# An expert stage with ten landing buffers, and small and big expert jobs interleaved piece by piece

## What was changed

The expert stage gets four landing buffers more (`raw2`), where `x_hi` and `x_lo` of the dense part lay, so the ring has ten (`RING`). The order of work becomes: two big jobs alone (`single`), then three pairs, each of one big and one small job (`pair`). In a pair the weight pieces alternate, two of the big job and two of the small one, and TensorE works through them in that order, unit by unit. The small job has buffers of its own for the rest: gather through `PJ[0]` into `xs`, gate and up products in the first 256 columns of `SB[0]` and `SB[1]` (the big job's in `PJ[0]` and `PJ[1]`, in every unit), result in `OB`, and a scatter of its own (`scatter_small`) in plain float32 from `ys` and `puts`, after that of the big job. All loops over jobs but that for overflow are unrolled. The arithmetic of a piece and the number of pieces stay. Cut diff; the "@@" lines name the engine:

```diff
-JOB_RANK = [0, 1, 4, 2, 5, 3, 6, 7]
-EARLY = NRAW + HI_AHEAD // 2
+JOB_RANK = [0, 4, 5, 1, 6, 2, 7, 3]
+SINGLES = BIGS - SMALLS
+PAIR = 2 * JOB
+PAIR0 = SINGLES * JOB
+OVER0 = PAIR0 + SMALLS * PAIR
+RING = NRAW + 4
...
+            raw2 = sb("raw2", [P, RING - NRAW, COLS], scope=moe)
+            sg = sb("sg", [P, 512], scope=moe)
...
+        def big_at(b, p):
+
+            if b < SINGLES:
+                return JOB * b + p
+            return PAIR0 + PAIR * (b - SINGLES) + 4 * (p // 2) + p % 2
+
+        def small_at(t, p):
+
+            return PAIR0 + PAIR * t + 4 * (p // 2) + 2 + p % 2
+
+        def expert_slot(at):
+
+            i = at % RING
+            return raw[:, i, :] if i < NRAW else raw2[:, i - NRAW, :]
+
+        def expert_half(at, half):
+
+            return expert_slot(at)[:, HCOLS * half:HCOLS * half + HCOLS].rearrange("p (k c) -> p k c", k=4)
+
+        def landing(at):
+
+            return (at // RING + 1 + (MOE0 // NRAW if at % RING < NRAW else 0)) * 16
...
-            def big_loads(b, e, q0, q1, after_small=None):
-
-                for q, (kind, n, half) in list(enumerate(job_order()))[q0:q1]:
-                    if q < NRAW and after_small is not None:
-                        sp.wait_ge(piece_used, after_small * JOB + (JOB - NRAW + q + 1))
-                    else:
-                        sp.wait_ge(lo_done, b * HJOB + 2 * (MOE0 + q - NRAW + 1))
-                    expert_piece(q % NRAW, expert_source(e, kind, n, half))
...
+            def wait_free(at):
+
+                before = at - RING
+                if at < NRAW:
+                    sp.wait_ge(lo_done, 2 * (MOE0 + at - NRAW + 1))
+                    return
+                if at < RING:
+                    sp.wait_ge(xt_psum, 4)
+                    return
+                if before < PAIR0:
+                    sp.wait_ge(lo_done, 2 * (MOE0 + before + 1))
+                    return
+                t, place = divmod(before - PAIR0, PAIR)
+                p = 2 * (place // 4) + place % 2
+                if place % 4 < 2:
+                    sp.wait_ge(lo_done, 2 * (MOE0 + PAIR0 + JOB * t + p + 1))
+                else:
+                    sp.wait_ge(piece_used, JOB * t + p + 1)
+
+            def expert_piece(at, e, p):
+                kind, n, half = job_order()[p]
+                wait_free(at)
+                sp.dma_start(expert_slot(at), expert_source(e, kind, n, half)).then_inc(landed[at % RING], 16)
+
+            def single_loads(b, e):
+                for p in range(JOB):
+                    expert_piece(big_at(b, p), e, p)
+
+            def pair_loads(t, big_e, small_e):
+                for k in range(0, JOB, 2):
+                    for p in (k, k + 1):
+                        expert_piece(big_at(SINGLES + t, p), big_e, p)
+                    for p in (k, k + 1):
+                        expert_piece(small_at(t, p), small_e, p)
+
+            single_loads(0, 0)
             sp.wait_ge(table_ready, 1)
-            with sp.Fori(0, SMALLS) as t:
-                big_loads(t, expert(t * 2), EARLY, JOB)
-                small_loads(t, t, expert(t * 2 + 1))
-                big_loads(t + 1, expert(t * 2 + 2), 0, EARLY, after_small=t)
-            big_loads(SMALLS, expert(2 * SMALLS), EARLY, JOB)
-            big_loads(SMALLS + 1, expert(2 * SMALLS + 1), 0, JOB)
+            single_loads(1, expert(1))
+            for t in range(SMALLS):
+                pair_loads(t, expert(SINGLES + 2 * t), expert(SINGLES + 2 * t + 1))
...
@@ ScalarE @@
+            def pair(t):
+
+                b = SINGLES + t
+                q = 0
+
+                def used(count=1):
+
+                    nonlocal q
+                    for _ in range(count):
+                        i = q + HI_AHEAD
+                        if i < HJOB:
+                            split_expert(b, i)
+                        elif t < SMALLS - 1:
+                            split_expert(b + 1, i - HJOB)
+                        q += 1
+
+                def hs_part(n):
+                    act.wait_ge(small_psum, t * UNITS + (n + 1))
                     act.activation(hs, TP[0][:, 0:256], ACT.Copy).then_inc(small_hT, 1)
 
                 for n in range(UNITS):
+                    used(2)
                     if n:
-                        hT_part(n - 1)
-                    if n == 2:
-                        put_part(J)
+                        hT_part(b, n - 1)
+
+                    act.wait_ge(half_used, b * HJOB + 2 * (6 * n if n else 2))
+                    act.wait_ge(hm_done, b * UNITS + (n + 1))
+                    act.activation(sg[:, :], PJ[0][:, :], ACT.Silu).then_inc(silu_done, 1)
+                    used()
+                    if n:
+                        hs_part(n - 1)
+                    used()
+
                     act.wait_ge(piece_used, t * JOB + (6 * n if n else 2))
+                    if t or n:
+                        act.wait_ge(small_hm, t * UNITS + n)
+                    act.activation(sgs, SB[0][:, 0:256], ACT.Silu).then_inc(small_silu, 1)
...
@@ TensorE @@
+            def scatter_small(t, r):
+
+                if r == 0:
+                    pe.wait_ge(ys_done, t + 1)
+                    pe.wait_ge(puts_done, t + 1)
+                    pe.wait_ge(sc_add, 4 * (SINGLES + t) + 4)
+                else:
+                    pe.wait_ge(ss_add, 2 * t + 1)
+                for i in range(2):
+                    for m in range(2):
+                        rows = slice(SLOTS * m, SLOTS * m + SLOTS)
+                        c = P * (2 * r + i)
+                        ins = pe.matmul(TP[1 + m][:, 256 * i:256 * i + 256], ys[rows, c:c + P], puts[rows, :],
+                                        start=True, stop=True)
+                        if i == 1:
+                            ins.then_inc(ss_psum, 1)
+
...
+                pe.wait_ge(xg_lo_done, b + 1)
+                pe.wait_ge(xs_done, t + 1)
                 for n in range(UNITS):
-                    G, U = PJ if n % 2 == 0 else SB
-                    if n >= 2:
-                        pe.wait_ge(small_hm, t * UNITS + (n - 1))
-                    up_piece(G, 0)
+                    q = up_first(n)
+                    pe.wait_ge(silu_done, b * UNITS + (n + 1))
+                    up_half(b, q, PJ[0][:, :], 0)
                     if n:
-                        turn_hidden(n - 1)
+                        if t or n > 1:
+                            pe.wait_ge(small_hT, t * UNITS + (n - 1))
+                        turn_hidden(b, n - 1)
+                    else:
+                        scatter(b - 1, 0, TP[1])
+                        scatter(b - 1, 1, TP[2])
+                    up_half(b, q + 2, PJ[0][:, :], 1)
+                    if t or n:
+                        pe.wait_ge(small_silu, t * UNITS + n)
+                    small_up(SB[0], q // 2, 0)
+                    if n:
+                        small_turn(n - 1)
+                    small_up(SB[0], q // 2 + 1, 1)
+                    if n == 0:
+                        scatter(b - 1, 2, TP[1])
+                        scatter(b - 1, 3, TP[2])
                     if n == 1:
-                        scatter(J, 1)
-                    if n == 2:
-                        pe.wait_ge(sc_add, J * 4 + 5)
-                        put_transpose(J)
-                    up_piece(G, 1)
-                    if n == 1:
-                        scatter(J, 2)
-                    up_piece(U, 0)
-                    if n == 1:
-                        scatter(J, 3)
-                    up_piece(U, 1)
-                    if n == 0:
-                        scatter(J, 0)
+                        if t:
+                            pe.wait_ge(ys_done, t)
+                        put_transpose(True)
+                    pe.wait_ge(hm_done, b * UNITS + (n + 1))
+                    up_half(b, q + 4, PJ[1][:, :], 0)
+                    up_half(b, q + 6, PJ[1][:, :], 1)
+                    if n == 0 and t:
+                        scatter_small(t - 1, 0)
+                    if t or n:
+                        pe.wait_ge(small_hm, t * UNITS + n)
+                    small_up(SB[1], q // 2 + 2, 0)
+                    small_up(SB[1], q // 2 + 3, 1)
+                    if n == 0 and t:
+                        scatter_small(t - 1, 1)
                     if n:
-                        down_piece(n - 1, 0)
+                        if n == 1:
+                            pe.wait_ge(sc_add, 4 * b)
+                            if t:
+                                pe.wait_ge(ss_add, 2 * t)
+                        down_half(b, n - 1, 0)
+                        down_half(b, n - 1, 1)
                         if n == UNITS - 1:
-                            turn_hidden(n)
-                        down_piece(n - 1, 1)
-                gather(J + 1)
-                down_piece(UNITS - 1, 0)
-                down_piece(UNITS - 1, 1)
-
-            def put_transpose_over(s):
-                for tt in range(2):
```

(231 more changed lines are left out.)

381 lines of the change are left out of this document (179 added, 202 removed).

## The computation

```python
def swiglu(h, wg, wu, wd):
    return (jax.nn.silu(h @ wg) * (h @ wu)) @ wd

def moe_ffn(h, router, wg, wu, wd):        # 8 experts, hidden width 3584
    logits = jnp.einsum('bld,de->ble', h, router).astype(jnp.float32)
    top_v, top_i = lax.top_k(logits, TOP_K)
    w = jax.nn.softmax(top_v, axis=-1)
    comb = jnp.sum(jax.nn.one_hot(top_i, N_EXPERTS, dtype=jnp.float32) * w[..., None], axis=-2)
    y = jnp.zeros_like(h)
    for e in range(N_EXPERTS):
        y = y + comb[..., e:e + 1] * swiglu(h, wg[e], wu[e], wd[e])
    return y
```

## Where the time went without the edit

| | |
|---|---|
| median of 3 runs | 1675.1 us (1674.68 to 1675.81) |
| profiled execution | 1673.67 us, span 1671.8 us |
| TensorE (PE) busy | 1581.5 us, 95% of the span |
| VectorE (DVE) busy | 1058.3 us, 63% |
| ScalarE (ACT) busy | 839.1 us, 50% |
| DMA | 450.68 MB, mean 270 GB/s |
| chain that ended last | PE 80%, DMA 12%, DVE 4%, issue 2%, ACT 1% |

### One profiled run, no edit

The page is one execution under the profiler, slowest core; times in us unless marked ns, Lnnn a source line. Parts: engine busy times, 40 slices in busy tenths (PEclk is TensorE's granted clock), DMA queues, the critical chain, the costliest instruction groups (busy, mean ns, idle before and its releaser), DMA issues.

```text
span 1671.8 us, 26628 instructions
## 1 busy us (share of the span) xinstructions
PE 1581.5 (95%) x10040; PEld 1301.4 (78%) x10040; DVE 1058.3 (63%) x1635; ACT 839.1 (50%) x1200; POOL 1.6 (0%) x10
## 2 busy tenths in 40 slices
PE   8999999999999999799998999988999989999995
PEld 7988899999999889688743788634887536888884
DVE  6668666665476767799510899203996107998984
ACT  5236654444442665377400677103775006777772
POOL 0000000000000000000000000000000000000000
PEclk9999999999999999799999999999999999999998
DMA  8423344445443334299799999799997999998980
GB/s 333 152 102 108 120 152 177 176 163 181 161 152 126 113 116 173 82 336 361 287 422 421 413 367 362 321 422 420 383 360 297 421 421 421 362 368 322 350 334 27
DMA packets 62756, 450.68 MB, mean 270 GB/s; under 512 B 6960, under 2 KB 7088, under 8 KB 8624
## 3 DMA queue, kind: packets, MB, share of 16 engines
q1 hardware_dynamic: 62208, 447.84, 69.2%
q10 hardware_dynamic: 432, 1.23, 0.2%
HBM read 447.99 MB, written 1.05 MB: 269 GB/s over the span
## 4 chain that ended last, share of the span: by engine, by line
PE 80%; DMA 12%; DVE 4%; issue 2%; ACT 1%; DVEq 0%; SPq 0%; ACTq 0%
PE pj L1403 15%; PE pj L1405 15%; PE pj L1404 15%; DMA raw<-m_u 9%; PE tp L1403 4%; PE tp L1405 4%; PE tp L1404 4%; PE s L1403 3%; PE s L1405 3%; PE s L1404 3%; PE pj L1806 3%; DMA raw<-m_g 2%; PE s L1806 2%; PE ob L1412 1%; PE ob L1503 1%
## 5 line engine op out<-in xcount | busy, mean ns | idle before, releaser
L1268 DVE TENSOR_TENSOR w_lo<-raw,w_hi 128x1024 fp32r<-128x1024 f32 x415 | 497.9, 1222 | 55.0 <-ACT w_hi L488 48.3
L488 ACT ACTIVATE w_hi<-raw 128x1024 fp32r<-128x1024 f32 x414 | 434.3, 1060 | 134.5 <-PE s L1405 45.8
L1403 PE MATMUL pj<-x_hi,w_hi 128*128 128x272 f32 (+1 forms) x1120 | 332.4, 297 | 2.6 <-DVE x_lo L909 1.2
L1405 PE MATMUL pj<-x_hi,w_lo 128*128 128x272 f32 (+1 forms) x1120 | 323.1, 288 | 0.0
L1404 PE MATMUL pj<-x_lo,w_hi 128*128 128x272 f32 (+1 forms) x1120 | 322.1, 288 | 0.0
L481 ACT ACTIVATE w_hi<-raw 128x1024 fp32r<-128x1024 f32 (+1 forms) x186 | 192.2, 1042 | 164.1 <-PE pj L1405 164.1
L802 DVE TENSOR_TENSOR w_lo<-raw,w_hi 128x1024 fp32r<-128x1024 f32 (+1 forms) x185 | 223.2, 1208 | 31.1 <-ACT w_hi L481 30.0
L1403 PEld LDWEIGHTS pj<-x_hi,w_hi 128*128 128x128 f32 x1120 | 213.0, 190 | 7.5 <-DVE w_lo L802 2.2
L1404 PEld LDWEIGHTS pj<-x_lo,w_hi 128*128 128x128 f32 x1120 | 213.2, 190 | 0.8
L1405 PEld LDWEIGHTS pj<-x_hi,w_lo 128*128 128x128 f32 x1120 | 213.0, 190 | 0.0
L1403 PE MATMUL pj<-w_hi,xg_hi 128*128 128x512 f32 x320 | 129.5, 405 | 14.9 <-DVE xg_lo L1250 6.6
(11 more groups left out here) (297 smaller groups left out, 2352.0 us busy)
## 6 DMA issues: line engine op xcount, KB each, us to landing
raw<-m_g SPq DMA_DIRECT2D x112, 1024.0 KB, 7.5
raw<-m_u SPq DMA_DIRECT2D x112, 1024.0 KB, 7.2
raw<-m_d SPq DMA_DIRECT2D x112, 1024.0 KB, 7.5
raw<-w_in SPq DMA_DIRECT2D x40, 1024.0 KB, 4.8
raw<-f_g SPq DMA_DIRECT2D x11, 1024.0 KB, 4.8
raw<-f_u SPq DMA_DIRECT2D x11, 1024.0 KB, 4.8
raw<-w_out SPq DMA_DIRECT2D x8, 1024.0 KB, 4.8
raw<-f_d SPq DMA_DIRECT2D x8, 1024.0 KB, 4.9
```

The source lines that it names most:

```text
L488: act.activation(ring(w_hi, i, k, c), src, ACT.Copy).then_inc(hi_done, 1)
L1268: dve.tensor_tensor(ring(w_lo, i, k, c), src, ring(w_hi, i, k, c).bitcast(F32), ALU.subtract).then_inc(lo_done, 1)
L1403: pe.matmul(out, l_hi, r_hi, start=first, stop=False)
L1405: return pe.matmul(out, l_lo, r_hi, start=False, stop=last)
```

## Timing with the edit

Change in run time: -1.8%.

The change makes the kernel faster: 1643.8 us (median of 4 runs, 1642.9 to 1646.0) against 1674.9 us before, a ratio of 0.9819 with a 95% interval of 0.9802 to 0.9836, so 1.8% less time. The forecast was 1608 us, with 1634 us as the upper end of its range: the direction was right, and about half of the expected gain came.

The account below looks back on a forecast made before the run. TensorE was taken to set the pairs, with DMA close: 950 + 618 = 1568 us, with the tail 1596 us, 3 us more as a timed run 1599 us, 9 us for waits 1608 us; range 1586 to 1634 us.

Parts of the forecast that it names:

- TensorE's waits for weights: Small jobs in the expert stage: pairing each with a big job removes TensorE's waiting for pieces, its work nearly unchanged.
- That the pairs begin near 950 us: Start of the pairs: two single jobs of 126.6 and about 123 us put it near 950 us.
- That each hand-over has the other job's matmuls behind it: In the pairs: behind each TensorE hand-over to ScalarE and VectorE stand 3.5 us or more of the other job's matmuls.
- the 43 us that the pairs took over the forecast: The three pairs were forecast at 618 us, set by TensorE, against 599 us of DMA.
- A pair's TensorE work of 206 us: TensorE in one pair: 122 us big job, 74 us small pieces, 10 us small job's transposes, gather and scatter.
- The 122 us put in for a big job: TensorE in a pair: a big job keeps it busy for its whole 122.2 us.
- The 84 us put in for a small job: TensorE in a pair: 42 x 1.75 = 74 us for small pieces, 10 us for transposes, gather and scatter.
- The tail: End behind the pairs: 24.8 us before, growing by about 3 us for the small job's own scatter.
- The 9 us added for waits: Allowance on 1599 us, as the limits lie close and only four of ten buffers are left for landings in flight.
- That the two limits lie close: In the pairs: one pair costs DMA 208 us and TensorE 206 us.
- The danger named as strongest: TensorE waits at hand-overs: 3.5 us in each of 21 units would give 1682 us; held unlikely, slower 0.04.

## Looking back

### Why the prediction was wrong

The main cause of the gain is the one forecast: TensorE's waits for weights went. Before, three small jobs of about 100 us each kept TensorE waiting, while VectorE and ScalarE had about 10 us of work each; TensorE's waits for a landing were 32.0 us in 59 places, and after the change there are none. From the first matmul of the first job to the copy of the last big job's result the expert stage shrank from 952.0 to 918.5 us, with TensorE busy for 907.5 and 911.2 us; the stage began 3.4 us earlier, and the end behind it grew by 6.3 us: 30.6 us of span in all. With the small jobs' transfers halved, the last pair took 209.0 us, as it does with all of them (208.9 us), so transfers no longer set its length.

Which half of the change did it is not shown. No run has ten landing buffers with the jobs one after the other. Four pieces more ahead at 2.48 us each are 10 us of lead for each small job, against 11 us in which TensorE stood idle there, and the big jobs of the kernel before ran transfers at 324 to 363 GB/s where its small jobs drew 406. By this estimate the deeper ring alone could have taken away much of the waiting. The interleaved order with eight buffers, one run, took 1660.3 us, 12 us less than the kernel before on that chip.

What made the forecast of 1608 us miss 1643.8 us, term by term:

- **That the pairs begin near 950 us held**: 948.9 us.
- **That each hand-over has the other job's matmuls behind it, and so enough of them, was the step that failed.** It is true inside the units, not at a pair's end. There ScalarE's program has the split of the next pair's first piece ahead of the copy of the last hidden block. The piece had not landed, since twelve pieces took some 29.9 us at 421 GB/s and TensorE used them in 29.13 us; ScalarE stood idle for 5.45 us, and TensorE, with 3.65 us of small matmuls left, paused for 3.7 us. Behind the pause the granted clock was 0.50 for 19.9 us, which cost 9 us more by the spacing of the matmuls. This came twice. With only the order of that copy and that split changed, the pairs took 636.8 instead of 661.1 us and the kernel 1623.6 instead of 1642.2 us (the changed kernel's 1643.8 us, brought to that run's chip by its ratio to the kernel before). So 24 of the 43 us that the pairs took over the forecast went with this order, and 18.6 us of the kernel's time; in the run with the changed order the pairs began 3.3 us later, as the clock was down for 7 us behind the gathers ahead of them. Of the 18.6 us the two pauses are 7.3 us, and the slow clock, at 11 us, is the bigger part. With the pauses filled by matmuls for nothing, 8.7 us of them, the kernel took 1632.8 us on the same chip, which gives 11 us for the clock again.
- **A pair's TensorE work of 206 us was too small.** Without any pause the three pairs took 211.7, 216.1 and 209.0 us, 636.8 us against 618, which is the other 19 us. The 122 us put in for a big job came from a stretch that began 9.5 us inside the job; from end to end that job took 131.8 us, 129.2 us of it busy, and even the last big job, which gathers nothing, had 124.2 us busy. The 84 us put in for a small job (74 for its pieces, 10 for the rest, taken near the lower of the bounds 74 and 96.1) were 88.6 us of busy time from end to end; the 64 gather matmuls at a pair's end alone take 7 us at full clock, both jobs' together. The sum by these rows, 217.8 us, is in turn 2 to 9 us more than the pairs took; no run was made for that difference.
- **The tail was forecast at 27.8 us and took 31.2 us**: the small job's scatter and its additions into `h`, one behind the other, cost 6 us and not 3.
- **The 9 us added for waits** were spread over the whole and tied to no place; the two waits of TensorE that matter, 7.3 us, have a place and a cause, and the clock behind them had no term at all.
- **That the two limits lie close held.** Transfers at 421 GB/s need 209 us for a pair (forecast: 208).
- The danger named as strongest, a hand-over stall in each of 21 units, did not come: the units inside a pair repeat every 29.1 to 29.5 us, some 204 us in seven, and TensorE has no pause in them. That is the margin of ten buffers: with eight, pauses of about 1 us appear inside the units, the one at a pair's end grows to 5.8 us, and the kernel takes 1660.3 us.

The sum: 661.1 - 618 = 43.1 us, tail 3.4 us, start -1.1 us, the allowance of 9 us taken off: 36.4 us, and 35.8 us were measured.

### What to carry to other kernels

Where an engine's program looks ahead (here ScalarE splits weights six halves early), walk through it at the seam between two jobs, not only in the steady part: a look-ahead into the next job must not stand ahead of the last thing that the present job needs from that engine, or one late landing becomes a pause of the busiest engine. Cost such a pause with the slow clock behind it. And cut the stretches from which a job's cost is read at an event that the jobs have in common, from end to end, with the gathers and scatters at their seams in them.

### What the runs showed of the hardware

- A pause of 3.66 us was followed by a loss of 9.2 us, 2.5 times as much again, by the spacing of the matmuls. Behind it the granted clock stayed at 0.50 for 19.9 us though TensorE had no idle time, through 64 small matmuls (64 and 128 columns, 0.213 us from start to start where full clock has 0.112) and into the 512-column ones.
- The same 64 matmuls without a pause ahead of them were at six of nine places (three in each of the three kernels that had no pause) followed by a shorter stretch at the lower level, with a mean of 0.51 to 0.62 over 4.5 to 7.1 us, and at the others by none. Why one gather brings it and the next doesn't stays open; no run here was made for it.
- Transfers of 1 MiB pieces ran at a mean of 421 GB/s for 155 us beside TensorE at full load without making it slower: the last pair took 208.9 us with all the bytes and 209.0 us with a quarter of them left out. But 421 GB/s is just under what a unit of 29.13 us with twelve such pieces asks for (432 GB/s), and ScalarE's waits for landings grew from 0.4 to 5.4 us in the course of a pair.
